# Kernel: second token tile loaded ahead of key panels 4 to 7, and unread products in TensorE's waits at the end of a recurrence and of a norm chain

### Which function is being tuned?

```python
y = rms_norm(h, norm_g[i, 0])
# token mixer, state per head 64 x 64, one step per token:
sa = einsum('bhij,bhj->bhi', state, a)
state = state * w + sa[..., None] * b + v[..., None] * k
y = einsum('bhij,bhj->bhi', state, r)
# group norm of y per head, bonus, gate, output projection w_o, then
h = h + rms_norm(y, norm_g[i, 1])
y = conv_ffn(rms_norm(h, norm_g[i, 2]), ...)      # D_MODEL 1024, D_FF 2816
h = h + rms_norm(y, norm_g[i, 3])
```

### What does the change do?

`first_loads` keeps x tile 0 and panels 0 and 1. Panels 2 and 3 and the two parts of `lora_cur` are issued at the start of the next block. Behind them now come the zero column and x tile 1, and then panels 4 to 7.

In the recurrence, at the last chunk of group 1, TensorE makes between 4 and 20 products ahead of each of ten steps, and 60 after the last one: a 128 x 128 float16 identity by itself, into columns 0 to 127 of bank INV of group 0, which nobody reads any more. In the finish it makes 28 transposes of the float32 identity ahead of `project(0)`, 48 ahead of `turn(2)` and 18 behind it, into columns 0 to 127 of bank 7, which the FFN writes afresh later on.

```diff
--- before.py
+++ after.py
@@ -372,11 +372,8 @@
         def first_loads(sp):
 
             sp.dma_start(xb[:, :, :], x_rows[0:TB, :, :].rearrange("n p d -> p n d")).then_inc(x_loaded, 16)
-            for p in range(4):
+            for p in range(2):
                 load_panel(sp, p)
-            for at, n, of in ((0, LW, "rwkv_w1"), (LW, LA, "rwkv_a1")):
-                sp.dma_start(lora_cur[:, :, at:at + n], a[of][0, :, :].rearrange("(c p) f -> p c f", p=P))\
-                  .then_inc(lora_loaded, 16)
 
         def load_panel(sp, p):
             sp.dma_start(panels[p % 4].rearrange("p (c f) -> p c f", f=P), wk_dram[:, :, p * P:(p + 1) * P])\
@@ -407,6 +404,14 @@
                     sp.dma_start(xb[:, :, :], x_rows[TB * tt:TB * (tt + 1), :, :].rearrange("n p d -> p n d"))\
                       .then_inc(x_loaded, 16)
 
+                for p in range(2, 4):
+                    load_panel(sp, p)
+                for at, n, of in ((0, LW, "rwkv_w1"), (LW, LA, "rwkv_a1")):
+                    sp.dma_start(lora_cur[:, :, at:at + n], a[of][0, :, :].rearrange("(c p) f -> p c f", p=P))\
+                      .then_inc(lora_loaded, 16)
+                sp.wait_ge(set_up, 3)
+                sp.dma_start(y_dram[:, :, 0:1], zero[:, :, :], allow_slow_non_contiguous=True).then_inc(y_stored, 16)
+                load_x(1)
                 for p in range(4, KC):
 
                     sp.wait_ge(wk_hi, p - 3)
@@ -427,9 +432,7 @@
                 sp.wait_ge(wk_lo_late, 1)
                 sp.dma_start(wa2_raw[0:LW, :], a["rwkv_w2"][0, :, :]).then_inc(wa2_loaded, 16)
                 sp.dma_start(wa2_raw[LW:LW + LA, :], a["rwkv_a2"][0, :, :]).then_inc(wa2_loaded, 16)
-                sp.wait_ge(set_up, 3)
-                sp.dma_start(y_dram[:, :, 0:1], zero[:, :, :], allow_slow_non_contiguous=True).then_inc(y_stored, 16)
-                load_x(1)
+
                 def store_y(tt):
                     sp.wait_ge(yt_ready, CREDIT + 2 * TB * (tt + 1))
                     sp.dma_start(y_dram[:, :, 1 + tt * T:1 + (tt + 1) * T], yT[tt % 2][:, :, 1:T + 1])\
@@ -1836,7 +1839,17 @@
                                           moving[d, g * GP + p, :], start=True, stop=True)
                     mm.then_inc(filled[chain_of[name]][g], 1)
 
+                KEPT_BUSY = {"r0": 9, "d0": 9, "r1": 9, "d1": 9, "zn": 11, "rb": 4, "rk": 20, "Y": 20, "centred": 10, "var": 20}
+
+                def keep_busy(n):
+
+                    for _ in range(n):
+                        T.matmul(banks[0][INV][:, 0, 0:P], ident16[:, :], ident16[:, :], start=True, stop=True)
+
                 def do(name, i, g):
+                    if i == NI - 1 and g == NG - 1 and name in KEPT_BUSY:
+                        wait_taken(pe, 0, NI - 1, f"wT{LEVELS[-1]}")
+                        keep_busy(KEPT_BUSY[name])
                     if name == "rhs_k":
                         if i == 0:
                             wait_set_up(pe)
@@ -1958,6 +1971,7 @@
                         mm.then_inc(filled[SOL][g], 1)
 
                 all_steps(do)
+                keep_busy(60)
 
 
 class FinishSignals:
@@ -2147,13 +2161,21 @@
                                               k.ident[:, :])
                         mm.then_inc(t_made, 1)
 
+                def keep_busy(n):
+
+                    for _ in range(n):
+                        T_.transpose(bank[7][:, 0:P], k.ident[:, :], k.ident[:, :])
+
+                keep_busy(28)
                 project(0)
                 project(1)
                 pe.wait_ge(small_loaded, 48)
                 T_.transpose(bank[6][:, 0:(TAPS + 1) * FC], conv_rows[:, :], k.ident[0:(TAPS + 1) * FC, 0:(TAPS + 1) * FC])\
                   .then_inc(conv_turned, 1)
                 project(2)
+                keep_busy(48)
                 turn(2)
+                keep_busy(18)
 
                 def into(f):
                     s = f % 2
```

### What did one profiled run look like?

How to read it: one execution, slowest core, us unless ns; L and a number is a source line. 1 busy time by engine, 2 the same in 40 slices (tenths; PEclk the granted TensorE clock), 3 DMA queues, 4 the chain that set the end, 5 groups by cost and what they waited for, 6 DMA issues and landing times. The chain is left out here.

```text
span 1515.3 us, 36597 instructions; the slowest of 8 cores (1495.6 to 1515.3 us)
## 1 busy us (share of the span) xinstructions
PE 1336.9 (88%) x15026; PEld 1185.9 (78%) x15026; DVE 971.4 (64%) x1510; ACT 795.2 (52%) x1439; POOL 551.5 (36%) x484
## 2 busy tenths in 40 slices
PE   1698998989988999896999999999989877799997
PEld 0688887878876788785888888888878755799886
DVE  3238876886789724155676766667656625677776
ACT  3446676666664321333666666666654524444443
POOL 2013323331464421643535344453533420233442
PEclk9799999999999999997999999999999977899999
DMA  4524542454467753277122212123211107256650
GB/s 113 111 57 109 119 101 87 114 124 86 134 156 196 189 165 106 77 234 253 58 75 70 86 58 86 59 85 115 71 58 31 42 29 191 88 177 185 181 167 28
DMA packets 152051, 169.52 MB, mean 112 GB/s; under 512 B 8830, under 2 KB 134990, under 8 KB 151886
## 3 DMA queue, kind: packets, MB, share of 16 engines
q1 hardware_dynamic: 151886, 167.18, 39.0%
HBM read 115.11 MB, written 52.04 MB: 110 GB/s over the span
## 5 line engine op out<-in xcount | busy, mean ns | idle before, releaser
L1567 POOL TENSOR_TENSOR tT<-att_b,masks_memory 128x1024 f16<-128x1024 f32 x32 | 76.2, 2381 | 251.0 <-DVE att_b L1785 251.0
L1731 DVE CAST_PREDICATED t<-masks_memory,bank_inv 128x512 f16<-128x512 uint32 x128 | 90.7, 709 | 114.5 <-PE bank_inv L1913 114.4
L1672 ACT ACTIVATE u<-bank_inv 128x512 f16<-128x512 f32 x192 | 114.7, 598 | 60.8 <-PE bank_inv L1894 50.2
L571 POOL TENSOR_TENSOR arena<-arena 128x256 f32<-128x256 f32 x64 | 52.0, 813 | 236.6 <-ACT arena L712 196.2
L2113 POOL TENSOR_TENSOR w_split<-w_raw,w_split 128x1024 fp32r<-128x1024 f32 x22 | 77.6, 3526 | 165.6 <-ACT w_split L2221 165.6
L1067 PE MATMUL pK<-mix_even,weights 128*128 128x256 f32 x768 | 117.9, 306 | 11.2 <-issue 11.2
L1067 PE MATMUL pK<-mix_odd,weights 128*128 128x256 f32 x768 | 118.8, 307 | 0.9 <-POOL mix_odd L580 0.9
L1067 PEld LDWEIGHTS pK<-mix_even,weights 128*128 128x128 f32 x768 | 105.3, 199 | 15.0 <-issue 11.6
L1067 PEld LDWEIGHTS pK<-mix_odd,weights 128*128 128x128 f32 x768 | 105.2, 198 | 5.0 <-POOL mix_odd L580 1.1
L1731 DVE CAST_PREDICATED tT<-masks_memory,bank_inv 128x512 f16<-128x512 uint32 x128 | 90.6, 708 | 8.2 <-PE bank_inv L1913 8.1
L865 DVE SCALAR_TENSOR_TENSOR mix_raw<-mix_raw,vec,y_both 128x256 f32<-128x256 f32 x128 | 80.1, 690 | 0.6
(11 more groups left out here) (310 smaller groups left out, 3821.6 us busy)
## 6 DMA issues: line engine op xcount, KB each, us to landing
scratch_rows<-arena SPq DMA_DIRECT2D x64, 386.0 KB, 3.9
w_raw<-in_ffn_w_in_dram SPq DMA_DIRECT2D x44, 512.0 KB, 5.4
first_rows<-scratch_rows SPq DMA_DIRECT2D x16, 772.0 KB, 4.5
rows<-scratch_rows SPq DMA_DIRECT2D x16, 772.0 KB, 4.5
w_raw<-in_ffn_w_out_dram SPq DMA_DIRECT2D x22, 512.0 KB, 6.5
xb<-in_x_dram SPq DMA_DIRECT2D x8, 1024.0 KB, 11.4
y_normed<-y_both SPq DMA_DIRECT2D x8, 1024.0 KB, 12.3
y_both<-y_normed SPq DMA_DIRECT2D x7, 1028.0 KB, 9.3
```

The lines of the kernel that those rows point to most:

```text
L571: G.tensor_tensor(out_rows[i][:, :, SA:SA + C], kk[i][:, :].rearrange("q (c t) -> q c t", t=C), ex[i][:, PRE, :, 0:C], ALU.mult).then_inc( ...
L1567: G.tensor_tensor(tT16[g][i % 2][:, :, :], att_b[g][:, :, :], start[:, :].unsqueeze(1).to_broadcast([P, GH, C]), ALU.mult).then_inc(tT_rea ...
L1672: nc.scalar.activation(out, in_, ACT.Copy, scale=scale).then_inc(took["act"][chain_of[name]][g], 1)
L1731: V.copy_predicated(halves_of_heads(table, m, part), halves(mask.bitcast(u32), m, part).unsqueeze(1).to_broadcast([P, GH, HC // m, m]), b. ...
```

### How fast was the old version?

| what | value |
|---|---|
| median of 3 runs, slowest core | 1520.34 us (1517.79 to 1523.21) |
| the profiled execution, its own time | 1517.06 us |
| its span on the slowest core, core 7 | 1515.3 us |
| spans of the other seven cores | 1495.6 to 1509.4 us |
| mean granted TensorE clock of core 7 | 0.958 of full |
| keys and values | up to 645.3 us |
| own tokens | up to 690.4 us |
| recurrence | up to 1257.3 us |
| norm chains and w_o | up to 1308.8 us |
| FFN | up to the end |

### What happened to the run time?

The edit saved 1.3% of the run time.

| | before | after |
|---|---|---|
| median of 4 runs | 1519.65 us (1517.79 to 1523.21) | 1500.57 us (1499.11 to 1503.33) |
| span of core 7, the slowest | 1515.3 us | 1498.5 us |
| mean of the eight cores' spans | 1504.3 us | 1487.7 us |

The ratio is 0.9874, 95% interval 0.985 to 0.9897: 19.1 us less. The sum of 21.1 us came out near that, but more than a third of its largest term, the 11.5 us of the loads, did not come. The stages of core 7 show which.

What follows compares the result with a forecast made beforehand. No single engine was taken to bound the kernel, but core 7's chain of stages. Loads 11.5, recurrence 6.6, `project(0)` 0.5 and FFN start 2.5 sum to 21.1 us, from the 1520.34 median to 1499, range 1493 to 1508.

Steps and rivals of the forecast that it cites:

- First start: Constants block at the start: without the blocking issues ScalarE starts when x tile 0 lands, gaining 7.4 us.
- a late panel 3 would hide: Start: a late panel 3 falls behind the blend of tile 0, for which ScalarE waits anyway; no cost.
- Second x tile: Before the keys: x tile 1, issued earlier, is there in time, so ScalarE's 4.09 us wait goes.
- Recurrence: Last chunk of group 1: unread products keep TensorE's clock full, saving 6.6 us.
- price of 0.056 us for one product: Recurrence: assumed pitch of a filler product, between 0.053 and 0.076 us; twenty make 1.12 us.
- `project(0)`: Finish: 28 transposes ahead of it raise the clock earlier; gain 0.5 us, bounds 0 and 2.3.
- FFN start: Finish: 48 and 18 transposes speed `turn(2)` and the gate, until VectorE's convolution is late; 2.5 us, bounds 0.3 and 3.3.
- the clock was not lost again ahead of `turn(2)`: Rival, finish: clock falls in the 1.6 us idle after the 48, losing the 2.5 us; 1501.5 us, chance 0.12.
- the transposes counted: Rival, finish: transposes don't count for the clock, so it loses 5.5 us instead of gaining 3.0; 1507.7 us, chance 0.07.
- the products held the clock: Rival, recurrence: products too thin to hold the clock, its 6.6 us stay and fillers outlast waits; 1508.5 us, chance 0.07.
- the start had been held by SP's issues: Rival, start: something other than the issues holds the constants block, so 7.4 us stay; 1506.6 us, chance 0.08.
- fillers go one at a time: Rival, finish: each transpose waits until the one before drains, 0.421 us each, making it slower; 1530 us, chance 0.03.

Runs made afterwards that it cites:

- first loads alone: Kernel before with panels 2, 3 and the low-rank weights moved behind the first loads, second x tile unmoved, no unread products; one execution, mean span 1501.6 us against 1504.3.
- second record: The changed kernel run again unaltered, on another chip; ratio to the kernel before 0.9898 (0.9863 to 0.9933).
- loads-alone record: The changed kernel without any unread product, only the two edits of SyncE's loads left; ratio to the kernel before 0.9936 (0.9897 to 0.9974).

### Why was the prediction right, and where it was not?

The time, its sign and its range held: 1499 forecast, 1500.6 measured, and on a second chip 1500.2. By terms, on core 7 unless said:

- **First start, 7.4 us.** The start itself gave 7.46. The step that failed is the next one: it was taken to pass on whole to TensorE ("a late panel 3 would hide"), and POOL stood nowhere in the sum. Before, POOL scaled the low-rank weights from 23.2 to 27.7 us, beside copies that VectorE reads out of PSUM, at no cost to them. The diff moves that load behind two panels and the vector work 7 us forward, and the scaling falls onto the blends. The term is 3.5 us instead of 7.4 (first loads alone: of 7.1 us at the first square, 3.5 at the first sum). Moving the weights to the front gave back 2.5 to 3.4.
- **Second x tile, 4.1 us.** 5.1 us by itself in the mean of the odd cores. The sum of the loads was 7.3, not 11.5: 4.2 too many.
- **Recurrence, 6.6 us.** From group 0's last copy to the root, 30.22 us became 23.57: 6.65. In the mean of the cores 6.3. The price of 0.056 us for one product held: 60 take 3.51 us and 20 take 1.29, so 40 more cost 2.22, 0.0555 each.
- **`project(0)`, 0.5 us.** 14.78 us at the first squares against 14.19 at the root: 0.6. In the mean of the cores 1.0 and, in the second record, 0.8. The 28 did run at half clock, 6.15 us for a forecast of 6.0, and `post_ffn` stayed the next wait.
- **FFN start, 2.5 us.** L2424 is 16.87 us sooner, 2.1 more than the first squares of the finish; at the end it is 2.0, and in the mean of the cores 1.4 and, in the second record, 1.9. On the way, at the second block's squares, the lead was 14.32 us: 0.46 had gone, in a stretch with the granted clock at 0.81 (11.34 us from the first squares to these; before, and in the second record without the 0.81, 10.88). POOL's split ended the convolution, as told.

By its rows the sum should have come out at 7.3 + 6.65 + 0.6 + 2.0 = 16.6 us, and the span of core 7 did: 16.8. The median's 19.1 lies 2.5 us above that and the second chip's 15.5 lies 1.1 below, both inside the spread that the middle of the kernel has from one execution to the next. So part of the agreement with 1499 is luck: by these rows the forecast should have been 1520.3 - 16.6 = 1503.7.

Of the rivals, the clock was not lost again ahead of `turn(2)` (1.09 us behind 1.49 idle), the transposes counted, the products held the clock, and the start had been held by SP's issues. That fillers go one at a time is refuted by 48 in 5.40 us, 0.113 each. The middle of the kernel, the tiles of the keys and what follows up to 1200 us, differs by up to 6 us between two records of one kernel; what decides that stays open.

### What carries over to other kernels?

When a load is moved, follow it to its reader and list what that engine then works beside: here a load off the critical path took half of the gain of one edit, because POOL's work on it then fell beside VectorE's. A tail of small products that wait for one another is worth filling with unread ones, but count what one costs and keep their sum under the shortest wait: 36 transposes in a gap for some 20 lost nearly what the higher clock won. And where the slowest of eight cores sets the time, read an edit of 3 us from its stage on all cores.

### What did the runs show of the hardware?

- POOL slows VectorE by what VectorE reads. Four blends with both tensors in SBUF took 1.67 us alone and 5.20 beside POOL's elementwise work, a split 1.22 and 3.36. The copies out of PSUM took 0.69 us beside the same POOL instructions and alone. A second tensor in SBUF is not needed, though: the first step of the FFN's convolution reads one, and took 0.41 us alone and 2.3 to 2.5 beside POOL's split of the out weights. The Trainium skill says ("GPSIMD Engine Reference", Section 1, Specifications) that POOL shares its SBUF interfaces with VectorE, and that instructions of VectorE in a two-port mode or with two SBUF inputs contend; the blends and the split agree with that, and in which mode the convolution's step ran no run here shows. The slow step stands in 21 of the 22 slices of both kernels, inside the round of ScalarE and VectorE that sets their 8.9 us. TensorE's products of a slice take 8.5 us at full clock (1346.99 to 1355.50 us in the second record), so by an estimate from these two figures no more than 0.4 us a slice, some 9 us in all, would be won before TensorE is the limit. No run tried it.
- A granted clock of 0.81 exists beside 1.00 and 0.50. It was in one of two records of the changed kernel, on all cores, and in the loads-alone record on cores 2 and 3 alone, for 154 us each. It came by pairs of cores: 75 us in all on cores 0 and 1, 30 on 2 and 3, 56 on 4 and 5, 66 on 6 and 7. The FFN's slices on core 7 kept their period of 8.9 us through it, since ScalarE and VectorE set it; its stretches were 4 to 13 us long, and in one of them TensorE's products of a slice took 9.5 us instead of 8.5, so by an estimate from these figures a longer one would have cost time. The Trainium skill ("TensorE: Matmul & The Clock Gate", Part 1, Seeing it yourself) tells of a current limit that takes a die to 13/16 once three of its cores run dense products; here eight cores were at such work in every record, most records never showed it, and in one it took two cores of a die and left the other two.
